# Third layer of a decoder trunk: input units with 512 moving columns, halves added on VectorE

## The diff under test

Units 0 to 10 use `unit_wide`: for each chunk of the contracted side one product of the high weights with high and low inputs side by side (512 columns), then the low weights with the high inputs (256 columns), into two banks. VectorE adds the two halves of columns into `decay[:, i % 2, :]`, and ScalarE's activations read that. The value units are loaded as halves of the contracted side with 512 output columns; two units fill two banks of 512 columns, evicted after the second. Some banks and waits move with it.

```diff
 HG_ORDER = [1024 + 256 * i for i in range(4)] + [256 * i for i in range(4)] \
-    + [3072 + 256 * i for i in range(3)] + [2048 + 256 * i for i in range(4)] + [3072 + 256 * 3]
+    + [3072 + 256 * i for i in range(3)] + [None] * 4 + [3072 + 256 * 3]
+VALUE_BANK = (6, 4)
...
-            for i in range(N_HG_IN):
+            for i in range(11):
                 load(sp, U_HG_IN + i, as_in, hg_in[:, :, HG_ORDER[i]:HG_ORDER[i] + UC])
+            for i in range(11, 15):
+                k, f = (i - 11) % 2, 2 * D + 512 * ((i - 11) // 2)
+                load(sp, U_HG_IN + i, as_half, hg_in[:, k * KH:(k + 1) * KH, f:f + 512])
+            load(sp, U_HG_IN + 15, as_in, hg_in[:, :, HG_ORDER[15]:HG_ORDER[15] + UC])
...
             for i in range(N_HG_IN - 1):
+                if i < 11:
+                    dve.wait_ge(w_used, U_HG_IN + i + 1)
+                    if i >= 2:
+                        dve.wait_ge(hg_ev, 2 * i - 2 if i < 6 else i + 3)
+                    parts_sum(decay[:, i % 2, :], 2 * (i % 2)).then_inc(hg_sum, 1)
                 if i < 4:
                     dve.wait_ge(hg_ev, 2 * i + 2)
...
-                        dve.tensor_tensor(lf_l[:, tt, v], bank[:, 2 + q, :], lf_h[:, tt, v], ALU.subtract).then_inc(hg_l, 1)
+                        dve.tensor_tensor(lf_l[:, tt, v], bank[:, q, :], lf_h[:, tt, v], ALU.subtract).then_inc(hg_l, 1)
...
-                act.wait_ge(w_used, U_HG_IN + i + 1)
-                src = bank[:, (U_HG_IN + i) % 2, :].rearrange("p (a t) -> p a t", a=2)
+                if i < 11:
+                    act.wait_ge(hg_sum, i + 1)
+                src = decay[:, i % 2, :].rearrange("p (a t) -> p a t", a=2)
...
-                else:
-                    act.activation(val_n[:, :, (i - 11) * UC:(i - 10) * UC], src, ACT.Copy).then_inc(hg_ev, 1)
+                elif i % 2 == 0:
+                    act.wait_ge(w_used, U_HG_IN + i + 1)
+                    for tt in range(TT):
+                        v = slice((i // 2 - 6) * 512, (i // 2 - 5) * 512)
+                        act.activation(val_n[:, tt, v], bank[:, VALUE_BANK[i // 2 - 6] + tt, :], ACT.Copy).then_inc(hg_ev, 1)
                 if i < N_HG_IN - 2:
                     split_high(act, U_HG_IN + i + 3)
...
+            def half_to_tokens(u0, half, b):
+                wait_split(pe, u0)
+                wh, wl = as_half(w_h, u0 % S), as_half(w_l, u0 % S)
+                for tt in range(TT):
+                    t = slice(tt * P, (tt + 1) * P)
+                    for c in range(KH):
+                        k = half * KH + c
+                        last = three(bank[:, b + tt, :], h_h[:, k, t], h_l[:, k, t], wh[:, c, :], wl[:, c, :], k == 0, k == KC - 1)
+                last.then_inc(w_used, 1)
...
             for i in range(N_HG_IN - 1):
-                if i >= 2:
-                    pe.wait_ge(hg_ev, 2 * (i - 1) if i < 6 else i + 3)
-                if i < 11:
-                    unit_to_features(U_HG_IN + i, (U_HG_IN + i) % 2, norm=2 if i == 0 else None)
+                if 2 <= i < 11:
+                    pe.wait_ge(hg_sum, i - 1)
+                if i == 0:
+                    unit_wide(U_HG_IN, 0, norm=2)
+                elif i < 11:
+                    unit_wide(U_HG_IN + i, 2 * (i % 2))
                 else:
-                    unit_to_tokens(U_HG_IN + i, (U_HG_IN + i) % 2)
+                    half_to_tokens(U_HG_IN + i, (i - 11) % 2, VALUE_BANK[(i - 11) // 2])
                 if i == 13:
+                    pe.wait_ge(hg_sum, 11)
...
-            pe.wait_ge(hg_ev, 18)
             pe.wait_ge(hg_l, 4)
             spans(0)
-            pe.wait_ge(hg_ev, 19)
             spans(1)
             for q in range(4):
                 tt, hq = q // 2, q % 2
+                if q == 2:
+                    pe.wait_ge(hg_ev, 19)
```

More of the change, by code:

```diff
@@ L204, in build @@
         f_gate, f_up = sem("f_gate"), sem("f_up")
-        hg_ev, hg_d, hg_ln, hg_t, hg_h, hg_l, hg_gg, hg_z = (sem(f"hg_{k}") for k in "ev d ln t h l gg z".split())
+        hg_sum, hg_ev, hg_d, hg_ln, hg_t, hg_h, hg_l, hg_gg, hg_z = (sem(f"hg_{k}") for k in "sum ev d ln t h l gg z".split())
         hd, hd_cp, sp_d, sp_e, sp_m, sp_k, sp_s, sp_c0, sp_c1 = (sem(k) for k in "hd hd_cp sp_d sp_e sp_m sp_k sp_s sp_c0 sp_c1".split())
@@ L755, in parts_sum @@
             def parts_sum(out_t, b):
-                return dve.tensor_reduce(out_t[:].rearrange("p (m t) -> p m t", m=2), bank[:, b:b + 2, :].rearrange("p m (a t) -> p m t a", a=2),
+                return dve.tensor_reduce(out_t.rearrange("p (m t) -> p m t", m=2), bank[:, b:b + 2, :].rearrange("p m (a t) -> p m t a", a=2),
                                          AX.X, ALU.add)
@@ L764, in ffn_gate_sum @@
                     dve.wait_ge(f_silu, j * 2 + s0)
-                parts_sum(gate_f, 0).then_inc(f_gate, 1)
+                parts_sum(gate_f[:], 0).then_inc(f_gate, 1)
             def ffn_mul(s0, j2, used):
@@ L770, in ffn_mul @@
                     dve.wait_ge(f_mul, j2 + s0)
-                parts_sum(up_f, 2).then_inc(f_up, 1)
+                parts_sum(up_f[:], 2).then_inc(f_up, 1)
                 dve.wait_ge(f_up, j2 + (s0 + 1))
@@ L1373, in _ @@
                         tt, hq = q // 2, q % 2
-                        act.activation(lf_h[:, tt, hq * 512:(hq + 1) * 512], bank[:, 2 + q, :], ACT.Copy).then_inc(hg_h, 1)
+                        act.activation(lf_h[:, tt, hq * 512:(hq + 1) * 512], bank[:, q, :], ACT.Copy).then_inc(hg_h, 1)
             for g in range(GROUPS):
@@ L1789, in _ @@
                         for h in range(4):
-                            last = pe.transpose(bank[:, 2 + q, h * P:(h + 1) * P], log_f[:, 4 * hq + h, tt * P:(tt + 1) * P], ident[:])
+                            last = pe.transpose(bank[:, q, h * P:(h + 1) * P], log_f[:, 4 * hq + h, tt * P:(tt + 1) * P], ident[:])
                         last.then_inc(hg_t, 1)
```

## What the kernel has to compute

```python
h = rms_norm(x, mix_norm[1])
q, f, i, g = jnp.split(h @ hgrn_w_in[0], 4, axis=-1)   # h 256 x 1024, w_in 1024 x 4096
# f -> log_f and k = 1 - exp(log_f); q -> silu(q); i is the value; g -> silu(g)
o = chunked_recurrence(silu(q), k, i, log_f)
x = x + (rms_norm(o) * silu(g)) @ hgrn_w_out[0]
```

## Where the time went without the edit

| | |
|---|---|
| time, median of 3 | 1471.85 us |
| profiled execution, span | 1468.9 us |
| TensorE busy | 99% |
| VectorE busy | 82% |
| ScalarE busy | 68% |
| input units 0 to 14 of the third layer | about 322.9 to 411.2 us of the span |
| experts | about 508 to 1460 us of the span |

### One profiled run, no edit

One profiled execution on the slowest core, in us unless ns is written; L12 is line 12 of the kernel. 1 busy time (PEld: TensorE's weight loads), 2 busy tenths in 40 slices (PEclk: granted clock), 3 DMA queues, 4 the chain that ended last, 5 costly groups with the idle time before them and its releaser, 6 DMA issues.

```text
span 1468.9 us, 19231 instructions
## 1 busy us (share of the span) xinstructions
PE 1448.3 (99%) x7569; PEld 1226.0 (83%) x7569; DVE 1209.6 (82%) x1073; ACT 1003.9 (68%) x896; POOL 145.8 (10%) x214
## 2 busy tenths in 40 slices
PE   8999999999999999999999999999999999999998
PEld 7977888889998788788888888888888888888886
DVE  7976766666476799998988988988898898888997
ACT  5676443455446677777777777777777777777774
POOL 8405300000253002000000000000000000000200
PEclk9999999999999999999999999999999999999999
DMA  9504855546510299999999999999999999999994
GB/s 349 175 6 167 286 189 184 199 126 218 174 59 29 89 376 391 413 396 398 355 380 408 372 374 404 367 373 403 377 366 390 378 363 386 379 346 377 411 395 164
DMA packets 208307, 440.32 MB, mean 300 GB/s; under 512 B 7105, under 2 KB 56442, under 8 KB 208170
## 3 DMA queue, kind: packets, MB, share of 16 engines
q1 hardware_dynamic: 204880, 424.78, 78.6%
q0 software_dynamic: 3296, 14.33, 2.5%
q10 hardware_dynamic: 42, 0.01, 0.0%
HBM read 432.27 MB, written 9.96 MB: 301 GB/s over the span
## 4 chain that ended last, share of the span: by engine, by line
PE 92%; DVE 3%; ACT 2%; DMA 1%; issue 1%; DVEq 0%; SPq 0%; ACTq 0%
PE bank L1545 25%; PE bank L1547 25%; PE bank L1546 25%; PE bank L1586 6%; PE bank L1589 3%; PE bank L1820 2%; PE bank L1980 2%; DMA raw<-in_moe_w_in 1%; DVE w_l L299 1%; PE bank L1705 1%; ACT w_h L294 1%; PE bank L1801 1%; PE bank L1802 0%; DMA raw<-in_ab_w_in 0%; PE bank L1694 0%
## 5 line engine op out<-in xcount | busy, mean ns | idle before, releaser
L299 DVE TENSOR_TENSOR w_l<-raw,w_h 128x2048 fp32r<-128x2048 f32 x402 | 919.9, 2291 | 163.1 <-ACT w_h L294 162.3
L294 ACT ACTIVATE w_h<-raw 128x2048 fp32r<-128x2048 f32 x402 | 771.2, 1919 | 328.7 <-PE bank L1547 259.7
L1545 PE MATMUL bank<-w_h,hs_h 128*128 128x512 f32 x892 | 353.7, 396 | 1.9 <-DVE w_l L299 1.3
L1547 PE MATMUL bank<-w_h,hs_l 128*128 128x512 f32 x892 | 348.1, 390 | 0.0
L1546 PE MATMUL bank<-w_l,hs_h 128*128 128x512 f32 x892 | 347.5, 390 | 0.0
L1545 PEld LDWEIGHTS bank<-w_h,hs_h 128*128 128x128 f32 x892 | 167.6, 188 | 36.5 <-DVE w_l L299 2.1
L1547 PEld LDWEIGHTS bank<-w_h,hs_l 128*128 128x128 f32 x892 | 167.4, 188 | 35.8
L1546 PEld LDWEIGHTS bank<-w_l,hs_h 128*128 128x128 f32 x892 | 167.8, 188 | 32.9
L1545 PE MATMUL bank<-w_h,ma_h 128*128 128x512 f32 x448 | 174.7, 390 | 0.0
L1547 PE MATMUL bank<-w_h,ma_l 128*128 128x512 f32 x448 | 174.4, 389 | 0.0
L1546 PE MATMUL bank<-w_l,ma_h 128*128 128x512 f32 x448 | 174.4, 389 | 0.0
(11 more groups left out here) (318 smaller groups left out, 1642.6 us busy)
## 6 DMA issues: line engine op xcount, KB each, us to landing
raw<-in_moe_w_in SPq DMA_DIRECT2D x224, 1024.0 KB, 6.5
raw<-in_moe_w_out SPq DMA_DIRECT2D x112, 1024.0 KB, 6.4
raw<-in_ffn_w_in SPq DMA_DIRECT2D x22, 1024.0 KB, 5.0
raw<-in_hgrn_w_in SPq DMA_DIRECT2D x16, 1024.0 KB, 5.1
raw<-in_ffn_w_out SPq DMA_DIRECT2D x11, 1024.0 KB, 4.8
raw<-in_ab_w_in SPq DMA_DIRECT2D x10, 1024.0 KB, 11.4
raw<-in_ab_w_out SPq DMA_DIRECT2D x4, 1024.0 KB, 4.9
raw<-in_hgrn_w_out SPq DMA_DIRECT2D x4, 1024.0 KB, 4.9
```

Source lines behind the costliest of these rows:

```text
L294: act.activation(w_h[:, u0 % S, :], raw[:, u0 % R, :], ACT.Copy).then_inc(w_high, 1)
L299: eng.tensor_tensor(w_l[:, u0 % S, :], raw[:, u0 % R, :], w_h[:, u0 % S, :], ALU.subtract).then_inc(w_low, 1)
L1545: pe.matmul(o, a_high, b_high, start=start, stop=False, skip_group_check=True)
L1547: return pe.matmul(o, a_low, b_high, start=False, stop=stop, skip_group_check=True)
```

## Timing with the edit

The edit hardly moved the run time (+0.2%).

The changed kernel took 1474.18 us (median of 10 runs, 1473.29 to 1476.41) against 1471.74 us of the kernel before (median of 10 runs). The ratio is 1.002, with a 95% interval of 1.0011 to 1.0028: slower by 2.4 us.

What follows compares the result with a forecast made beforehand. TensorE set the pace before; with the change a VectorE-ScalarE ring (5.90 to 6.4 us a turn against 5.58) does. 3.0 us late, less 0.2 + 1.2 and 0.2, gives 1471.85 + 1.4 = 1473.3 us, range 1470.0 to 1475.6.

Steps and rivals of the forecast that it cites:

- The forecast of the ring: VectorE and ScalarE, units 0 to 10: sum, eviction, high copy, low subtraction, next sum; turns about 6.4, later 5.90 us, above 5.58.
- the start of the ring: First sum on VectorE: it can't start before 333.27 us, behind VectorE's small work.
- Unit 10 late by 3.0 us: TensorE: four turns of 6.4 and four of 5.9 us put unit 10 at 383.8 us, against 380.8 us before.
- Unit 10 and the value units win back 0.2 + 1.2 us: TensorE, from unit 10 to the last value unit: the products in the new form take 0.2 + 1.2 us less.
- The later wait for the last value eviction wins 0.2 us: Behind the value units: the later wait for their last eviction wins back about 0.2 us.
- about 3 us of idle time in every unit: VectorE in the kernel before: it idles about 3 us in each unit of 5.76 us, while TensorE sets the pace.
- The first unit's loss: TensorE, unit 0: about 0.7 us given back, as its low products can't fill the time in which the normalised input arrives.
- The strongest way to the faster side: VectorE and ScalarE overlap more, products alone count: about 1469.5 us, or a little under 1468.9; faster by over 0.2%: 0.08.

## Afterwards

### Why the prediction was right, and what it mis-sized

The main cause of the slowdown is a ring between VectorE and ScalarE that the change closes. The sum of unit i is needed before ScalarE evicts, ScalarE makes the high part of unit i+3 only behind that eviction, VectorE subtracts the low part, and only then comes the sum of unit i+1. TensorE follows it, since unit i+2 needs the banks that sum i frees. One turn took 6.45 us in the first four units and 5.93 us later, while TensorE needs 5.58 us for a wide unit and took 5.76 us for an old one. With two reorders that cut the ring (ScalarE's high copy ahead of its wait for the sum, VectorE's low subtraction right behind the sum) and every product, sum and bank kept, the stretch from the layer's first product to the recurrence fell from 90.60 to 86.19 us; before the change it was 88.35 us.

**The forecast of the ring held.** The prediction named this chain and gave it turns of 6.4 and 5.9 us from the trace of the kernel before; the trace after shows 6.45 and 5.93 us. It placed the start of the ring at the first sum, behind VectorE's small work, 10.39 us behind the layer's first product, and there it was; with two clears of 0.91 us moved from there into VectorE's idle time the stretch became 1.91 us shorter.
**The direction was right, the size was low.** 1473.3 us were forecast, 1.4 us over the kernel before; it became 1474.2 us, 2.4 us over, with an interval of 1.6 to 4.1 us, so the forecast lies just under it. The forecast 1.4 us were 3.0 - 0.2 - 1.2 - 0.2. The terms came out like this:

- Unit 10 late by 3.0 us: it was 3.31 us (61.13 against 57.82 us behind the first product). Eight turns were together 0.3 us longer than forecast, and a unit started 1.27 us and not 1.4 us behind the start of the sum that it needs. The forecast also took unit 10 of the kernel before to start at 380.8 us; its first product starts at 380.70 us.
- Unit 10 and the value units win back 0.2 + 1.2 us: it was 1.06 us. Unit 10 won 0.07 us, for the half that follows a wait took 2.90 us and not 2.79 us. From unit 11 to the recurrence it took 23.78 us (393.17 to 416.95), against 24.77 us before (386.46 to 411.23), so 0.99 us: units 11 and 12 took 5.47 and 5.50 us, units 13 and 14 5.57 us each. With the value units changed alone this part took 23.56 us, and with both reorders 23.59 us, 1.2 us under before. So that form is worth what was forecast when no ring stands ahead of it; behind the ring 0.2 us of it was lost.
- The later wait for the last value eviction wins 0.2 us: the gain was 0.44 us, as far as one can follow it. From the recurrence's first product to the router's first product there were 86.37 us before and 85.93 us after, and 85.89 or 85.90 us in the four other changed kernels. Behind that, the routing takes a different time in each execution (the first product of the experts started 96.64 to 98.21 us behind the recurrence's first product), so single traces don't show whether the gain reached the end.

The first two give 3.31 - 0.07 - 0.99 = 2.25 us, the difference of the stretches; less 0.44 us it is 1.8 us, inside the interval of the times. So the lateness was forecast 0.3 us too small and the win-back 0.3 us too large, which both made the forecast time too short; the last gain was forecast 0.2 us too small. What remains up to 2.4 us can't be told from noise.

The prediction also gave VectorE about 3 us of idle time in every unit of the kernel before. That holds from the fifth unit on (2.98 and 3.47 us); in the third and fourth, with the small work on decays and keys, it waited 1.15 and 1.87 us. The sum of the forecast doesn't use this figure.

**The first unit's loss was read right and did not matter.** Its products were forecast to lose about 0.7 us because the input arrives slower than they run. The wide unit took 6.74 us (326.35 to 333.09) against 5.99 us of the old form in the run with only the value units changed, a loss of 0.75 us. But the first sum started at 336.74 us, 3.65 us later, because VectorE had its earlier work to finish, the two clears last; so in the whole change this loss was hidden. It returns once the ring is cut: there the gain of the stretch was 2.16 us and not the 3 us that the products alone would remove.

**The strongest way to the faster side was not taken, and could be priced.** The prediction's other outcome was that VectorE and ScalarE overlap enough for the products alone to count, 1469.5 us or 2.35 us under the kernel before. With the ring cut by the two reorders the stretch was 2.16 us shorter than before, and the kernel took 1470.23 us against 1471.33 us of the kernel before in the same session. What was missing for it was not a faster engine but the order in two queues.

### What to carry to other kernels

When a new step goes between a producer and the engine that evicts, follow it round: if that engine's next preparation stands behind the eviction in its queue, the step is not added to idle time but to a ring, and the turn of the ring must be compared with the producer's period. An engine's idle time alone is no sign of room: VectorE idled 2.50 of 5.93 us in each later turn here, and its added work still cost time. In each queue, put the work that feeds the bottleneck ahead of waits that don't concern it: moving one copy and one subtraction turned a loss of 2.25 us in this stretch into a gain of 2.16 us.

The Trainium skill, "Perfetto Trace Analysis", section "Optimization Strategy", reads the same gap repeating on the engine that should be full as a possible sign of too few buffers. The waits of 0.6 us for the sum looked like that here, as unit i+2 needs the banks of unit i; with the copy and the subtraction moved forward the kernel had the same banks and no such waits, so the order alone removed them. More banks were not tried, but the trace bounds what they could give: the low part of unit 10 was ready at 386.29 us (the subtraction that starts at 384.00 us takes 2.29 us), so with any number of banks unit 10 could start at most 1.2 us before the 387.48 us at which it did. The ring holds back the weights as well as the banks.

### What the runs showed of the hardware

- The first half of a wide unit right behind a wait took 2.90 us (350.86 to 353.76) and 2.79 us in a stream. With unit 0 at 6.74 us and nine at 5.59 us, unit 10 would have started 57.05 us behind the first product; it started at 61.13 us. So eight units that each waited for a sum lost 4.1 us, of which 0.9 us are the slower halves behind the waits; the view of waits lists 1.8 us for the sum. Short stalls have to be read from starts.
- Products of 512 columns follow each other every 0.228 us here (24 in 5.47 us) and those of 256 columns every 0.120 us (48 in 5.76 us). So twice the columns in one product saved 5% of TensorE's time in a value unit, and the wide form, in which a third of the columns stays at 256, saved 3%. Gains of this size are easily lost to one added dependence.
- Between single executions the part behind the stretch differed by up to 3.1 us (1056.88 us with the high copy moved alone, 1059.99 us with both moves) while both kernels have the same work there. 1.6 us of it had come by the first product of the experts, none by the router. The mean granted clocks of these two executions were 0.999 and 0.996. Effects of one to two microseconds had to be read within the stretch.
